# Hybrid decoder layer: cache copies paced through the program, stages reordered, cache keys loaded once in fp32

## The chip, the cores and the metric

The kernel runs on 8 cores of one Trainium2 chip, each with its own part of the work and none waiting for another. The metric is the device time in microseconds (us) of the slowest core, as the median of several runs. A core has TensorE (matmul), VectorE (DVE), ScalarE (ACT), GpSimd (POOL) and SyncE (SP); SP, ACT and POOL each issue DMA transfers from their own in-order instruction stream, and all transfers run on the core's 16 DMA engines.

## What is computed

One layer of a decoder step, for four prompts of 2048 positions and for 32 requests of four new tokens with a cache of 2048 past K and V rows each:

```python
h = rms_norm(x, norm_pre)
z = h @ w_in                 # q | k | v | gate_attn | conv a | conv b | gate_conv
att = attend(q, k, v)        # 12 heads x 128; keys at distances 0..128 step 1, ..512 step 4, ..2048 step 16
u = c_a * sigmoid(c_b)
c = silu(layer_norm(depthwise_conv31(concat(prefix, u))))
c = c @ conv_pw_w + conv_pw_b
mix = concat(att * silu(g_att), c * silu(g_conv))
x + rms_norm(mix @ w_out, norm_post)
new_kv_sample = concat(cache_kv, new_kv)[:, 4:]      # each request's cache, moved up by four rows
```

Further outputs are K and V of the prompts and the last rows of the conv inputs. `new_kv_sample` is mostly a copy: 4 requests per core, 2044 old rows of 12 KB each.

## The kernel before

Each core takes one half (1024 positions) of one prompt, with the 1024 positions ahead of it as context ("c" beside its own "o"), and four requests. Python first makes one list of steps, `S`; then every engine's program walks that list in order and issues what is its own of each step, waiting on semaphores. So the place of a step in the list is its place in the queues of all engines that take part in it.

The stages, by the list:

- 17 tiles of x are loaded (SP), normalised (ACT, DVE) and transposed (TensorE); `fill` says which projections of head pair 0 follow which tile. Weights come in units of 256 columns, 2 MB in fp32, cast to bf16 by the load (POOL), three at a time in `wbf`.
- For each of six head pairs, `weave(F, A)` mixes the projections `F` (gates of this pair, then Q, K of the next one) with the attention `A` of this pair, and `V_steps` finish the next pair's V. `KO`, `VO` and `KVS` evict through three staging tiles `st` (ACT, L1364, L1367), from which stores to the outputs go (ACT queue, L1412, L1416) and DVE casts to bf16. V goes through a DRAM scratch (`vscr`) and comes back in two other orders (`V<-vscr`, SP). The bias table of a head (`Tt`, SP) is loaded two heads ahead, once the table it replaces has been read.
- Pair 5 has the conv's input projections `conv_in` in `F`; for each of four channel groups `ccr` loads 30 cached rows (SP, L1105), which TensorE transposes (L1253).
- The gates of the conv (`CG`), then one weave of `M` (conv taps L1266, layer norm, pointwise product, output projection L1332 with residual and store) with `CS`, the cache attention: 28 K and V tiles of 128 rows (4 requests by 7), of which `ctrans` transposes K, `cscore` makes scores and `cvalue` sums V. K and V tiles are loaded with a cast to bf16 (POOL, L1733), three buffers each.
- The cache copy, `copy_some`: 64 DRAM-to-DRAM transfers of 128 rows (1536 KB, SP, L1092). `copy_some(4)` stands behind each pair's weave and `copy_some(5)` behind the V steps of the first five; the rest stands at the end of the list.

The layer norm `ln(ci)` does, for each of three position ranges, sums, mean, variance, square root, scaling and activation in one step, in that order on DVE and ACT.

Of the kernel before, what the change touches and what calls it, by code (L numbers as in the profile page):

```python
# [142 lines left out]
def build():  # L143
# [127 lines left out]
    d_k = [G(f"d_kc{i}", 16) for i in range(NKV)]  # L271
    d_v = [G(f"d_vc{i}", 16) for i in range(NKV)]
# [16 lines left out]
    S = []  # L289
# [13 lines left out]
    def weave(main, side):  # L303
        ia = 0
        for n, f in enumerate(main):
# [14 lines left out]
    units = []  # L320
    for p in range(6):
# [5 lines left out]
    def load_unit():  # L327
        if units:
# [6 lines left out]
    for _ in range(3):  # L335
        load_unit()
# [13 lines left out]
    def done_with(last):  # L350
        for _ in last:
            load_unit()
# [150 lines left out]
    def KVS(p, last=()):  # L503
        def f():
            wk, wv = U["k", p], U["v", p]
            s = project("kvs", "o", [(0, 16, wk, None, 1024), (256, 16, wv, None, 1024)], last=last and [wk], p=p)
# [3 lines left out]
            done_with(last and [wk])  # L510
# [34 lines left out]
    def BW(p, q):  # L545
        def f():
            s = add("bw", p=p, q=q, ready=(D[2 * p].vos[2 * q - 3] if q >= 2 else D[2 * p].vcs[2 * q]))
# [114 lines left out]
    fill = {4: [Q(0, 0)], 5: [Q(1, 0)], 6: [KO(0, 0)], 7: [KO(0, 1)], 8: [Q(0, 1), Q(1, 1)], 9: [QS(0), KO(0, 2)], 10: [KO(0, 3)],  # L662
            11: [KT(0), KT(1)], 12: [VO(0, 0)], 13: [KC(0, 0)], 14: [KC(1, 0)], 15: [VO(0, 1)], 16: [VO(0, 2)]}
    for it in range(NT + 2):
        if it < NT:
            x1(it)
        if 0 <= it - 1 < NT:
# [1148 lines left out]
```

## Time and profile before

| | before |
|---|---|
| median of three runs | 1537.75 us (1536.16 to 1542.93) |
| the profiled execution | 1526.35 us |
| its span on core 3, the slowest | 1524.5 us |
| spans of the eight cores | 1472.1 to 1524.5 us |
| TensorE matmul busy | 1050.5 us (69%) |
| DVE, ACT busy | 458.3 us (30%), 354.7 us (23%) |
| SP queue's transfers | 152.35 MB, 40.4% of 16 DMA engines' span |
| POOL queue's transfers | 62.40 MB, 28.1% |
| ACT queue's transfers | 21.39 MB, 4.5% |

Times are of one core from its first to its last instruction. Busy shares are averages over stages with different limits; a stage is read from its own stretch and from what ended the waits in it.

### The profile page before, as it was taken

What the parts mean: (1) busy time and instruction counts of PE and PEld (TensorE: products, weight loads), DVE (VectorE), ACT (ScalarE), POOL (GpSimd) and SP (SyncE); (2) the same over time, 40 slices, a digit from 0 to 9 for tenths busy, and PEclk for the clock granted to TensorE, in tenths of its full rate; (3) what the DMA queues carried; (4) which work ended last, traced back from release to release, by engine and by line L of the source; (5) the groups of instructions that cost most, each with busy time, mean ns of one, the idle gap of its engine ahead of it and who ended that gap; (6) DMA issues with size and microseconds to landing.
All of it is one profiled execution on the core that took longest, in us unless ns stands there. A gap on an engine that the chain in (4) does not pass through costs nothing.

```text
span 1524.5 us, 21690 instructions; the slowest of 8 cores (1472.1 to 1524.5 us)
## 1 busy us (share of the span) xinstructions
PE 1050.5 (69%) x8688; PEld 676.4 (44%) x8688; DVE 458.3 (30%) x619; ACT 354.7 (23%) x639; POOL 74.4 (5%) x143
## 2 busy tenths in 40 slices
PE   1789995795689659957978860997685279996000
PEld 1457574563456346736555630553353144442000
DVE  2551241333133214332224210345134523432000
ACT  3662331131123112221223110221123522221000
POOL 1000000000000000000000100001011011100000
PEclk9999998898889889988989985998799589998555
DMA  9663529597969695978697799573944277762999
GB/s 236 200 185 98 121 65 177 132 165 167 168 150 177 141 201 117 220 143 215 107 244 182 156 156 222 70 225 49 186 84 84 60 148 173 179 178 46 151 166 286
DMA packets 59749, 237.52 MB, mean 156 GB/s; under 512 B 5410, under 2 KB 31298, under 8 KB 52435
## 3 DMA queue, kind: packets, MB, share of 16 engines
q1 hardware_dynamic: 13859, 152.35, 40.4%
q0 software_dynamic: 19408, 62.40, 28.1%
q10 hardware_dynamic: 26384, 21.39, 4.5%
q8 instruction: 71, 1.16, 0.3%
q14 instruction: 27, 0.22, 0.1%
HBM read 270.82 MB, written 128.36 MB: 262 GB/s over the span
## 4 chain that ended last, share of the span: by engine, by line
PE 50%; DMA 21%; DVE 7%; ACT 5%; issue 4%; another core or an unknown queue 3%; ACTq 0%; DVEq 0%; SPq 0%; POOL 0%; POOLq 0%
PE bank L1142 18%; PE bank L1139 12%; PE bank L1332 8%; DMA kvs<-st 8%; DMA kvo<-st 6%; PE bank L1266 3%; DMA xt<-xo 2%; DMA kbs<-ckv 2%; PE bank L1187 2%; DMA vscr<-Vn 1%; DVE hb L1549 1%; DMA V<-vscr 1%; ACT junk L1393 1%; DVE ad L1599 1%
## 5 line engine op out<-in xcount | busy, mean ns | idle before, releaser
L1142 PE MATMUL bank<-hTo,wbf 128*128 128x512 bf16 (+1 forms) x1728 | 291.4, 319 | 48.5 <-ACT st L1364 47.7
L1139 PE MATMUL bank<-wbf,hTo 128*128 128x256 bf16 (+1 forms) x1728 | 206.1, 282 | 19.9 <-ACT kTn L1421 19.9
L1142 PEld LDWEIGHTS bank<-hTo,wbf 128*128 128x128 bf16 x1728 | 130.7, 99 | 183.1 <-issue 69.5
L1139 PEld LDWEIGHTS bank<-wbf,hTo 128*128 128x128 bf16 (+1 forms) x1728 | 170.7, 100 | 47.8 <-issue 21.1
L1139 PE MATMUL bank<-wbf,hTc 128*128 128x256 bf16 x768 | 94.7, 290 | 59.6 <-ACT st L1364 59.6
L1433 ACT ACTIVATE Pt<-bank 128x512 bf16<-128x512 f32 (+2 forms) x132 | 73.3, 559 | 226.8 <-DVE bank L1587 219.0
L1587 DVE SCALAR_TENSOR_TENSOR bank<-bank,Tt 128x512 f32<-128x512 f32 (+2 forms) x132 | 84.5, 647 | 115.7 <-PE bank L1166 69.8
L1139 PEld LDWEIGHTS bank<-wbf,hTc 128*128 128x128 bf16 x768 | 79.5, 104 | 74.3 <-issue 60.9
L1142 PE MATMUL bank<-hTc,wbf 128*128 128x512 bf16 x384 | 87.2, 381 | 0.0
L1599 DVE RECIPROCAL ad<-ad 128x256 f32<-128x256 f32 x48 | 83.0, 1738 | 0.0
L1364 ACT ACTIVATE st<-bank 128x512 f32<-128x512 f32 x48 | 28.7, 598 | 227.8 <-DMA kvs<-st 86.8
L1712 POOL DMA_DIRECT2D wbf<-win x60 | 31.9, 538 | 967.7 <-PE bank L1142 577.2
L1332 PE MATMUL bank<-hTc,mixT 128*128 128x512 bf16 (+1 forms) x288 | 72.4, 396 | 5.8 <-DVE mixT L1677 5.8
L1332 PE MATMUL bank<-hTo,mixT 128*128 128x512 bf16 (+1 forms) x288 | 69.5, 385 | 0.0
L1266 PE MATMUL bank<-upb,Dg 128*128 128x512 bf16 x248 | 62.2, 407 | 0.0
L1187 PE MATMUL bank<-Pt,onesb 128*128 128x128 bf16 (+1 forms) x360 | 55.7, 224 | 0.0
L1304 PE MATMUL bank<-qs_all,kts 128*128 128x4 bf16 x336 | 12.5, 165 | 62.5 <-DVE kts L1660 55.9
L1142 PEld LDWEIGHTS bank<-hTc,wbf 128*128 128x128 bf16 x384 | 37.1, 99 | 40.4 <-issue 0.7
L1684 DVE TENSOR_TENSOR yo<-bank,gpost 128x512 f32<-128x512 f32 (+1 forms) x36 | 24.8, 689 | 99.5 <-ACT junk_o L1478 92.8
L1499 DVE CAST Vn<-st 128x512 bf16<-128x512 f32 x24 | 10.3, 427 | 144.0 <-ACT st L1364 144.0
L1487 DVE SCALAR_TENSOR_TENSOR sg<-sg,bank 128x512 f32<-128x512 f32 x24 | 16.5, 688 | 115.1 <-ACT sg L1358 115.1
L1229 PE MATMUL bank<-identb,hb 128*128 128x128 bf16 (+1 forms) x272 | 22.3, 247 | 40.4 <-DVE hb L1549 40.4
(145 smaller groups left out, 1096.7 us busy)
## 6 DMA issues: line engine op xcount, KB each, us to landing
kvs<-ckv SPq DMA_DIRECT2D x60, 1536.0 KB, 34.0
wbf<-win POOLq DMA_DIRECT2D x60, 512.0 KB, 14.3
kvo<-st ACTq DMA_DIRECT2D x48, 256.0 KB, 3.7
kbs<-ckv POOLq DMA_DIRECT2D x28, 384.0 KB, 6.2
vbs<-ckv POOLq DMA_DIRECT2D x28, 384.0 KB, 8.6
xt<-xo SPq DMA_DIRECT2D x8, 1024.0 KB, 13.6
xt<-xc SPq DMA_DIRECT2D x8, 1024.0 KB, 7.1
xr<-xo SPq DMA_DIRECT2D x8, 1024.0 KB, 10.6
```

What stands on the lines that cost most here:

```text
L1139: ins = h.matmul(bk(s.b)[0:n, dst:dst + 256], src[:, k, t0:t0 + n], wbf[w.j][:, k, :], start=(k == 0), stop=(k == 15), skip_group_check=many)
L1142: ins = h.matmul(bk(s.b)[:, dst:dst + n], wbf[w.j][:, k, coff:coff + 128], src[:, k, t0:t0 + n], start=(k == 0), stop=(k == 15), skip_grou ...
L1187: ins_ = h.matmul(part(bk(b)), lhs, mov, start=(b not in begun), stop=True, skip_group_check=True)
L1229: ins = h.transpose(bkb(s.b + q)[:, kk * 128:kk * 128 + rows], hb[s.ti % 3][0:rows, 128 * k:128 * k + 128], identb[0:rows, 0:rows])
L1266: ins = h.matmul(bk(s.b), Dg[:, k, :], upb[s.cc][:, t0 + k:t0 + k + 512], start=(k == 0), stop=(k == 30))
L1332: ins = h.matmul(bk(s.b)[0:s.rows, :], mixT[:, c, t0:t0 + s.rows], wo[c // 8][:, c % 8, 512 * s.n4:512 * s.n4 + 512], start=(c == 0), stop ...
L1364: h.activation(st[s.i], bk(s.b), AF.Copy).then_inc(s.out[0], 1)
L1433: h.activation(Pt[s.pi][:, 0:n], bk(s.b)[:, 0:n], AF.Exp).then_inc(s.P[0], 1)
L1587: h.scalar_tensor_tensor(v, v, SCALE, t, ALU.mult, ALU.add).then_inc(s.bias[0], 1)
L1599: h.reciprocal(v, v).then_inc(s.out[0], 1)
L1684: h.tensor_tensor(yo[s.o.i][0:s.rows, 512 * s.n4:512 * s.n4 + 512], bk(s.b)[0:s.rows, :], gpost[0:s.rows, 512 * s.n4:512 * s.n4 + 512], AL ...
L1712: h.dma_start(out=wbf[s.j][:, 8 * q:8 * q + 8, :], in_=win_d[s.u, :, 2048 * q:2048 * q + 2048].rearrange("p (k c) -> p k c", k=8)).then_in ...
```

## The change

Five things are changed together.

- Copies: `weave` takes a `pace` and issues one copy after every fourth of its main steps in the six pairs, and after every sixth in the gates and in `M`. Nothing calls for copies between the weaves, and by count none is left at the end: 51 lie in the pairs, 2 in the gates, 11 in `M`.
- What is copied: K rows that the cache attention loads anyway are not copied from DRAM. The 64 transfers are now 48 of 8 blocks of 12 whole rows (1152 KB), 8 of V rows alone in groups of four (49 minus one groups, then 47), and 8 of 256 V rows (1536 KB).
- K tiles are loaded in fp32 (`ck`, two buffers), stored from there to the new cache (SP, `kstore`) and cast to bf16 by ScalarE (`kcast`) into the one tile `kbs`. V tiles have two buffers. A K buffer is loaded again once its store has landed and its cast is done.
- Order: in the start, weights are issued behind the third x tile, K and V ones first, and projections follow the x tiles earlier; `KT`, `KVS` and `KS` are spread among the V projections; `ccr` is loaded one channel group ahead; the layer norm is split into `ln_sums`, `ln_scale` and `ln_act`, each for all ranges before the next.
- `weave` takes weights, by which `CS` is spread over `M`: more of it beside the layer norm's scaling.

```diff
-    NKV = 3
-    kbs = [tile(f"kbs{i}", 1536, BF16, at=82880 + 3072 * i) for i in range(NKV)]
-    vbs = [tile(f"vbs{i}", 1536, BF16, at=92096 + 3072 * i) for i in range(NKV)]
+    ck = [tile(f"ck{i}", 1536, at=82880 + 6144 * i) for i in range(2)]
+    kbs = tile("kbs", 1536, BF16, at=95168)
+    vbs = [tile(f"vbs{i}", 1536, BF16, at=a) for i, a in enumerate((98240, 40640))]
...
+    paced = [0]
+
+    def weave(main, side, pace, weights=None):
+
+        weights = weights or [1] * len(main)
+        ia, had, whole = 0, 0, sum(weights)
+        for f, w in zip(main, weights):
             f()
-            while ia < (n + 1) * len(side) // max(len(main), 1):
+            had += w
+            while ia < int(had * len(side) / whole + 1e-6):
                 side[ia]()
                 ia += 1
+            paced[0] += 1
+            if paced[0] % pace == 0:
+                copy_some(1)
+        for f in side[ia:]:
+            f()
...
+    units = [("q", 0, 0), ("k", 0, 6), ("v", 0, 12), ("g", 0, 18)]
+    for p in range(1, 6):
         units += [("q", p, p), ("k", p, 6 + p), ("v", p, 12 + p), ("g", p, 18 + p)]
     units += [("cb", 0, 26), ("ca", 0, 24), ("cb", 1, 27), ("ca", 1, 25), ("cg", 0, 28), ("cg", 1, 29)]
...
+    slot_idle = [True] * 3
+
+    def load_units(after=()):
+        while units and slot_idle[(wring.i + 1) % 3]:
             name, p, u = units.pop(0)
             j, need = wring.next()
-            w = add("w", j=j, u=u, need=need)
+            slot_idle[j] = False
...
+    def first_units(after):
+        load_units(after)
+        S[-3:] = [U["k", 0], U["v", 0], U["q", 0]]
...
-        return [VO(p, 0), VO(p, 1), VO(p, 2), BW(p, 2), VO(p, 3), VC(p, 3), BW(p, 3), VC(p, 2), VC(p, 1), BW(p, 1),
-                VC(p, 0, True), BW(p, 0)]
+        return [KT(2 * p), VO(p, 0), KT(2 * p + 1), VO(p, 1), KVS(p, True), VO(p, 2), BW(p, 2), KS(p), VO(p, 3), VC(p, 3), BW(p, 3),
+                VC(p, 2), VC(p, 1), BW(p, 1), VC(p, 0, True), BW(p, 0)]
...
-    bg = [(b, r0, min(128, 2044 - r0)) for b in range(4) for r0 in range(0, 2044, 128)]
+    bg = [(b, 16 * g0 + 4, 0, [[16 * 3072, 8], [1, 12 * 3072]]) for b in range(4) for g0 in range(0, 96, 8)]
+    bg += [(b, 16 * g0, 1536, [[16 * 3072, ng], [3072, 4], [1, 1536]]) for b in range(4) for g0, ng in ((1, 48), (49, 47))]
+    bg += [(b, r0, 1536, [[3072, 256], [1, 1536]]) for b in range(4) for r0 in (1536, 1792)]
...
+    fill = {2: [KO(0, 0)], 3: [VO(0, 0)], 4: [KO(0, 1), VO(0, 1)], 5: [Q(0, 0)], 6: [KO(0, 2), Q(1, 0)], 7: [VO(0, 2)],
+            8: [KO(0, 3), VO(0, 3)], 9: [BW(0, 2), Q(0, 1)], 10: [BW(0, 3), Q(1, 1), QS(0)], 11: [KT(0), KVS(0)], 12: [VC(0, 0), KT(1)],
+            13: [KC(0, 0), KS(0)], 14: [VC(0, 1), KC(1, 0)], 15: [VC(0, 2)], 16: []}
...
+        def rows_load(cc):
+            s = add("ccrload", cc=cc, after=ccr_free + C_free)
+            ccr_in[cc] = s.load = d_ccr.next()
...
-            weave(F, A)
-            copy_some(4)
-            weave([KT(2 * n), KT(2 * n + 1), KVS(n, True), KS(n)] + V_steps(n), after_A)
+            weave(F, A, 4)
+            weave(V_steps(n), after_A, 4)
             flush()
-            copy_some(5)
...
+    def kload(ci):
+
+        if ci < 28:
+            c = C[ci] = Step("ctile", b=CT[ci][0], ct=CT[ci][1])
+            c.i, need = kring.next()
+            add("kload", c=c, need=need, after=ck_after)
+            c.k = d_k[c.i].next()
+            t = add("kstore", c=c)
+            t.done = c.stored = d_ks[c.i].next()
+
+    def vload(ci):
+        if ci < 28:
+            c = C[ci]
+            c.vi, need = vring.next()
+            add("vload", c=c, need=need, after=ck_after + tail_end)
+            c.v = d_v[c.vi].next()
+
...
+    def kcast(ci):
+        def f():
+            nonlocal kbs_free
+            c = C[ci]
+            s = add("kcast", c=c, after=kbs_free + ck_after)
+            c.kb = s.out = a_kbs.next()
+            kring.freed[c.i] = (c.stored, s.out)
+            kload(ci + 2)
+        return f
...
+    weights = [0.8] * len(M)
+    M += [ln_sums(0), ln_sums(1), ln_sums(2), ln_scale(0), ln_scale(1), ln_scale(2)]
+    weights += [0, 0, 4, 3, 3, 1]
+    for ci in range(3):
+        M += [ln_act(ci, cc) for cc in range(4)]
+        weights += [1 if ci < 2 else 0] * 4
     M += [pwise(oc, ci) for ci in range(3) for oc in range(4)]
+    weights += [0.5] * 12
     M.append(out_begin)
+    weights.append(0)
     M += [out_bank(tt, n4) for tt in range(8) for n4 in range(4)]
-    weave(M, CS)
+    weights += [1] * 32
+    weave(M, CS, 6, weights)
     for n4 in range(4):
         out_bank(8, n4)()
     copy_some(len(bg))
-    outs = [d_kvs, d_cc, d_convl, d_convs, *d_st, *d_yo]
...
-                b, r0, nr = s.at
-                h.dma_start(out=kvs_d[b, r0:r0 + nr, :], in_=ckv_d[b, 4 + r0:4 + r0 + nr, :]).then_inc(s.done[0], 16)
+                b, r0, c0, shape = s.at
+                h.dma_start(out=bass.AP(kvs_d.tensor, (b * 2048 + r0 - 4) * 3072 + c0, shape),
+                            in_=bass.AP(ckv_d.tensor, (b * 2048 + r0) * 3072 + c0, shape)).then_inc(s.done[0], 16)
+            elif s.kind == "kstore":
+                c = s.c
+                e.wait_ge(c.k)
+                if c.ct < 3:
+                    g0 = 1 if c.ct == 0 else 0
+                    dst = bass.AP(kvs_d.tensor, (c.b * 2048 + 512 * c.ct + 16 * g0 - 4) * 3072, [[16 * 3072, 32 - g0], [3072, 4], [1, 1536]])
+                    h.dma_start(out=dst, in_=ck[c.i][4 * g0:128, :]).then_inc(s.done[0], 16)
+                else:
+                    r0 = 1536 + 128 * (c.ct - 3) - 4
+                    h.dma_start(out=kvs_d[c.b, r0:r0 + 128, 0:1536], in_=ck[c.i]).then_inc(s.done[0], 16)
             elif s.kind == "v2":
                 e.wait_ge(s.vw)
...
+            elif s.kind == "kcast":
+                e.wait_all(s.after)
+                e.wait_ge(s.c.k)
+                h.activation(kbs, ck[s.c.i], AF.Copy).then_inc(s.out[0], 1)
```

## Rows read from the trace of the kernel before

**Rows 1.** The page, part 2: the span in 40 slices, TensorE, its granted clock, and DMA.

```profile
PE   1789995795689659957978860997685279996000
...
PEclk9999998898889889988989985998799589998555
DMA  9663529597969695978697799573944277762999
```

**Rows 2.** Busy us (instructions) of PE, PEld, DVE, ACT, POOL by stage; clock, DMA share, GB/s.

```profile
51.00:167.00 116.00, 104.00 (x862) 72.49 (x861) 45.71 (x54) 54.41 (x80) 3.16 (x6) 0.97 0.56 149
...
380.00:529.00 149.00, 114.04 (x928) 79.43 (x926) 44.34 (x53) 32.25 (x59) 4.21 (x8) 0.89 0.80 159
...
892.00:1020.00 128.00, 74.17 (x659) 43.00 (x657) 30.00 (x52) 15.96 (x37) 3.20 (x6) 0.79 0.82 171
1020.00:1054.00 34.00, 29.72 (x196) 14.33 (x192) 17.99 (x21) 6.18 (x14) 0.77 (x2) 0.97 0.25 52
1054.00:1165.00 111.00, 81.35 (x814) 45.77 (x815) 32.87 (x53) 26.15 (x48) 16.73 (x30) 0.86 0.74 131
1165.00:1237.00 72.00, 25.50 (x291) 15.58 (x287) 37.52 (x57) 31.36 (x45) 6.40 (x12) 0.64 0.39 81
1237.00:1404.00 167.00, 148.48 (x1046) 73.24 (x1046) 52.57 (x92) 37.96 (x96) 14.73 (x27) 0.95 0.62 145
1404.00:1525.00 121.00, 0.00 (x0) 0.00 (x0) 2.34 (x1) 0.00 (x0) 0.15 (x1) 0.51 0.94 196
```

**Rows 3.** Timeline of SP's queue at the end: start, us, line, transfers.

```profile
1406.82 0.34 SPq L1123 DMA_DIRECT2D ys<-yo  x1
1407.21 13.81 SPq L1092 DMA_DIRECT2D kvs<-ckv  x15
```

**Rows 4.** Chain that ended last, in order of time, one pair: start, us, what.

```profile
397.13 27.80 DMA kvs<-st
...
488.64 23.96 DMA kvo<-st
```

**Rows 5.** Timeline of SP's queue, the same pair.

```profile
380.45 3.95 SPq L1092 DMA_DIRECT2D kvs<-ckv  x4
441.76 0.39 SPq L1097 DMA_DIRECT2D V<-vscr  x1
453.77 0.33 SPq L1101 DMA_DIRECT2D V<-vscr  x1
454.16 4.84 SPq L1092 DMA_DIRECT2D kvs<-ckv  x5
```

**Rows 6.** Waits: engine line, released by, us in total, times, longest.

```profile
ACT st L1364 <- DMA kvs<-st: 86.8, 5, 23.9
...
ACT st L1364 <- DMA kvo<-st: 79.0, 9, 18.7
...
PE bank L1253 <- DMA ccr<-cconv: 49.2, 1, 49.2
...
PE bank L1294 <- DMA kbs<-ckv: 28.3, 4, 13.4
```

**Rows 7.** The start: two lines of the chain, and a group of instructions by line.

```profile
3.56 21.69 DMA xt<-xo
...
51.08 5.51 PE bank L1142 x16
...
L1393 ACT ACTIVATE junk<-xt 128x2048 bf16<-128x2048 f32 (+1 forms) x17 | 32.4, 1908 | 18.9 <-DMA xt<-xo 18.9
```

**Rows 8.** DMA: packets by size, and some issues by kind: KB each, us to landing.

```profile
DMA packets 59749, 237.52 MB, mean 156 GB/s; under 512 B 5410, under 2 KB 31298, under 8 KB 52435
...
kbs<-ckv POOLq DMA_DIRECT2D x28, 384.0 KB, 6.2
...
ccr<-cconv SPq DMA_DIRECT2D x4, 60.0 KB, 8.9
...
kvs<-st ACTq DMA_DIRECT2D x12, 16.0 KB
...
cprow<-cpar SPq DMA_DIRECT2D x1, 70.0 KB
...
convs<-utail SPq DMA_DIRECT2D x4, 8.0 KB
convl<-utail SPq DMA_DIRECT2D x1, 60.0 KB, 5.1
```

**Rows 9.** Landing times, us: stores of y, then all transfers of the staging tiles.

```profile
L1123 SPq DMA_DIRECT2D y<-yo x8: 343/344/344, 1261.5 to 1384.4; - x8
...
DMA to landing us min/median/max: 4.9/8.6/10.6
...
DMA to landing us min/median/max: 2.2/3.7/26.1
```

More of the change, by code:

```diff
@@ L270, in build @@
     d_vw, d_vx, d_v2, d_v3 = (G("d_" + n, 16) for n in "vw vx v2 v3".split())
-    d_k = [G(f"d_kc{i}", 16) for i in range(NKV)]
-    d_v = [G(f"d_vc{i}", 16) for i in range(NKV)]
+    d_k = [G(f"d_kc{i}", 16) for i in range(2)]
+    d_ks = [G(f"d_kst{i}", 16) for i in range(2)]
+    d_v = [G(f"d_vc{i}", 16) for i in range(2)]
+    a_kbs = G("a_kbs")
     d_wo = [G(f"d_wo{i}", 16) for i in range(2)]
@@ L325, in build @@
     U = {}
-    def load_unit():
-        if units:
+    slot_idle = [True] * 3
+    def load_units(after=()):
+        while units and slot_idle[(wring.i + 1) % 3]:
             name, p, u = units.pop(0)
             j, need = wring.next()
-            w = add("w", j=j, u=u, need=need)
+            slot_idle[j] = False
+            w = Step("w", j=j, u=u, need=need + after)
             w.ready = [g.next() for g in d_w[j]]
             U[name, p] = w
-    for _ in range(3):
-        load_unit()
+            S.append(w)
+    def first_units(after):
+        load_units(after)
+        S[-3:] = [U["k", 0], U["v", 0], U["q", 0]]
     pj = Ring(2)
@@ L350, in done_with @@
     def done_with(last):
-        for _ in last:
-            load_unit()
+        for w in last:
+            slot_idle[w.j] = True
+        load_units()
     tiles = [("o", 128 * i, 128) for i in range(8)] + [("s", 0, 16)] + [("c", 128 * i, 128) for i in range(8)]
@@ L505, in f @@
             wk, wv = U["k", p], U["v", p]
-            s = project("kvs", "o", [(0, 16, wk, None, 1024), (256, 16, wv, None, 1024)], last=last and [wk], p=p)
+            s = project("kvs", "o", [(0, 16, wk, None, 1024), (256, 16, wv, None, 1024)], last=[wk] if last else [], p=p)
             staged(s, ksb_free)
@@ L509, in f @@
             D[2 * p].ks = s.cast
-            done_with(last and [wk])
+            done_with([wk] if last else [])
         return f
@@ L666, in build @@
             x1(it)
+            if it == 2:
+                first_units((X[2].load,))
         if 0 <= it - 1 < NT:
@@ L740, in f @@
                 b, _ = pj.next()
-                s = add("ccr", cc=cc, b=b, after=ccr_free + C_free)
-                s.load = d_ccr.next()
+                s = add("ccr", cc=cc, b=b)
+                s.load = ccr_in[cc]
                 s.pe = pe_ccr.next()
@@ L766, in build @@
     th_out = {}
+    ccr_in = {}
     uf_free = ()
@@ L816, in build @@
     F = [CG(oc, c) for oc in range(4) for c in range(3)]
-    weave(F, later)
+    weave(F, later, 6)
     mix_end = (v_mix.now(), v_an.now(), a_ad.now(), v_rec.now())
@@ L895, in sums @@
             s.sd = a_lsd.next()
-            s.rstd = v_rstd.next()
             s.need = bank(b, s.mean)
@@ L899, in sums, with ln_scale, f, ln_act @@
             s.xa = v_xa.next()
-            s.xn = v_xn.next()
-            s.ca = []
-            s.t = []
-            s.y4 = []
-            s.tfree = []
-            for cc in range(4):
-                s.tfree.append(t_free[cc % 2])
-                s.t.append(a_t.next())
-                s.y4.append(a_y4.next())
-                s.ca.append(v_ca.next())
-                t_free[cc % 2] = (s.ca[-1],)
-            s.conv = pe_conv.now()
-            s.q1all = v_q1.now()
-            ca_done[ci] = s.ca[-1]
-        return sums
+        return f
+    def ln_scale(ci):
+        def f():
+            s = add("lnscale", ci=ci, x=LN[ci])
+            s.rstd = v_rstd.next()
+            LN[ci].xn = s.xn = v_xn.next()
+        return f
+    def ln_act(ci, cc):
+        def f():
+            s = add("lnact", ci=ci, cc=cc, xn=LN[ci].xn, tfree=t_free[cc % 2], conv=pe_conv.now(), q1all=v_q1.now())
+            s.t = a_t.next()
+            s.y4 = a_y4.next()
+            s.ca = ca_done[ci] = v_ca.next()
+            t_free[cc % 2] = (s.ca,)
+        return f
     t_free = [(), ()]
@@ L935, in build, with f @@
     ck_after = att_end + mix_end
-    def cload(b, ct):
-        s = Step("ctile", b=b, ct=ct)
-        s.i, need = kring.next()
-        vring.next()
-        t = add("cload", c=s, need=need + vring.freed[s.i], after=ck_after)
-        s.k, s.v = d_k[s.i].next(), d_v[s.i].next()
-        return s
+    def kload(ci):
[13 more added lines that the diff above has]
+    def kcast(ci):
+        def f():
+            nonlocal kbs_free
[4 more added lines that the diff above has]
+            kload(ci + 2)
+        return f
     CT = [(b, ct) for b in range(4) for ct in range(7)]
@@ L1054, in out_bank @@
         return f
-    for ci in range(NKV):
-        C[ci] = cload(*CT[ci])
+    tail_end = (cv.done[0], cv.done[1])
+    for ci in range(2):
+        kload(ci)
+        vload(ci)
     w = add("wo", half=1, after=cg_end)
@@ L1102, in sync_program @@
                             in_=bass.AP(scr_d.tensor, s.p * 2048 * 256, [[4096, 128], [1, 4096]])).then_inc(s.done[0], 16)
-            elif s.kind == "ccr":
+            elif s.kind == "ccrload":
                 e.wait_all(s.after)
```

101 lines of the change are left out of this document (53 added, 48 removed).

## The prediction, made before the changed kernel was run

> **What bounds the kernel now.** I read the stages first, then what ended the waits inside them. The slices and the table by stage [rows 1, 2] show TensorE busy at a high clock in most stages and three kinds of holes. The largest is the end: from 1404 to 1525 us no matmul runs, the DMA engines are busy 0.94 of the time, and the SP queue's timeline [rows 3] shows why: 15 of the 64 DRAM-to-DRAM cache copies are issued only at 1407.21, behind the last output. They take 1524.5 - 1407.2 = 117 us, so 7.8 us each, or 7.4 us of all 16 DMA engines.
>
> The second kind lies in the attention, in each of the five pairs that still prepare a next one. The stretch 380 to 529 has 114 us of matmuls in 149 us at clock 0.89 [rows 2]. The chain puts 27.80 us of it on `kvs<-st` and 23.96 us on `kvo<-st` [rows 4]: small stores from the staging tiles, of 16 and 256 KB. Just before each, SP had issued 4 and 5 copies in one go [rows 5]. ScalarE can't evict into a staging tile whose store hasn't landed (86.8 and 79.0 us over the kernel), and the 60 KB load of `ccr` was once 49.2 us late behind 5 copies [rows 6].
>
> The third is the layer norm, 1165 to 1237: 25.5 us of matmuls in 72 us at clock 0.64, DMA at 0.39 [rows 2]. The output stage, 148 us busy in 167 at 0.95, is bound by TensorE itself.
>
> **Start.** The weights of three units are now issued behind x tile 2. In the trace the chain sits 21.69 us on an x load that shares the DMA engines with them, and the first projection runs at 51.08 us [rows 7]. Three x tiles alone, 3 MB, land in half that; the first unit follows. The projections can begin near 28 us; what they then have to do is the same (104 us between 51 and 167, [rows 2]). Bounds: 0, if x tiles become the limit, and 23 us. I take **-20 us**: the attention starts at 147 instead of 167.
>
> **Pairs 0 to 4.** Before, 167 to 892, or 145 us each. By count, the new pacing gives 34 steps per pair, so 8.5 copies of 1152 KB in place of 9 of 1536. SP issues ahead of time until it meets a wait, so program order alone doesn't pace; its waits are the two bias-table loads of a pair and the two loads of V. Between them stand 2 to 3 copies, then 3 ahead of the V2 load, instead of 4 and 5. The bursts get shorter, not single. With three staging tiles filled some 3.5 us apart, most of a 12 to 18 us burst is covered by the matmuls between. Without the two waits the stretch 380 to 529 has 149 - 28 - 24 = 97 us of TensorE; allowing the slow clock after what stays, 97 to 105. What is late next is the DMA: 0.80 x 149 = 119 us per pair, of which 9 x 7.4 = 66 are copies and 53 other transfers.
>
> Here the form of the new copies counts. The page says that only 5410 packets are under 512 B [rows 8]. All payload packets of this program are of 512 B or more, so these are the completions, one per transfer and DMA engine it runs on. There are 136 transfers on SP, 90 on ACT and 125 on POOL (31 kinds, of which five stand in the rows): 351 x 16 = 5616. The 206 missing are exactly those of the transfers whose outermost dimension has no factor 16: `kvs<-st` (4 requests by 4 rows: 4 engines, 12 missing, 12 times = 144), `convs<-utail` (4 rows: 4 x 12 = 48), `cprow` (35 rows: 7 engines, 9), `ccr` and `convl` (30 rows: 15 engines, 4 + 1). So a transfer runs on as many engines, up to 16, as divide its outermost counts. The Trainium skill, "DMA: Bandwidth & Descriptors", section "Why a DMA increments its semaphore by 16 and not by 1", states the same: the largest k up to 16 that divides the slowest dimension of both patterns. By that rule, the trace agrees to the packet.
>
> By these counts the first 48 new copies (8 blocks of 12 rows) run on **8 engines**. Of the eight that follow, the four with 47 groups of 4 rows run on **one engine**, and so do the four K stores of a request's first tile (31 groups against 124 partitions).
>
> An 8-engine copy: if memory is the limit, 1152/1536 x 7.4 = 5.5 us; if each engine is, twice that, 11. The 1 MB y store landed in 4.9 us at best and a small store in 2.2 [rows 9], so 64 KB per engine in 2.7 us, 24 GB/s per engine, while the copies at the end run at 13 (96 KB per 7.4 us): with all 16 at it memory is the limit, with 8 the engine nearly is. 144 KB at 24 GB/s is 6.1 us; I take 6.5. Per pair on the eight busy engines: 8.5 x 6.5 + 53 = 108. I take **110 us a pair**, 5 x 35 = 175 us less: the last pair starts at 697.
>
> **Last pair.** 128 us before, 49 of them the wait for `ccr` [rows 2, 6]. The load is now issued a step group ahead, and three copies at most stand before it. Floor 79 us of TensorE; the weights and w_out with nine copies ask more of the DMA. I take 100, so the conv gates start at **797**, against 1020 before.
>
> **From the gates to the outputs.** Before 1020 to 1237, 217 us, 28 of it waits for K loads and 46 without matmuls in the layer norm [rows 2, 6]. Eleven copies, two of them on one engine, come in here, one more of that kind (the 52nd) lies in the gates, and the 50th still runs. SP has to push all K stores through the same queue. One-engine copy: 47 x 4 x 6 KB = 1.155 MB, at 24 GB/s 48 us, at 13 GB/s 87; I take 50. One-engine K store, 0.762 MB: 31 to 57; I take 31, as it reads from SBUF like the row. The other K stores are 2 us.
>
> K has two fp32 buffers. A buffer's next load needs its store landed; POOL waits for that with the V loads and w_out behind it, SP waits for each load to land before it issues the store with all later copies and x and y transfers behind, and ScalarE, which now casts (1536 of the 2048 columns of a 1.91 us pass [rows 7], so 1.4 us, 28 times = 40 us, hidden beside a ScalarE that is under half busy), waits for the load with the evictions behind it. Followed along engine 0, in us from the gates' start: the 50th copy ends at 25, the 52nd at about 83 with the K and V loads sharing; the store of tile 0 lands at 134 (half of w_out, 8 MB in fp32, shares), so tile 2 is in at 142, where TensorE wants it near 58. The 54th copy ends at 200, tile 6 is in at 211; the 56th at 268, then the one-engine store of tile 7 at 303, tile 9 at 311. The conv, over at 145 before, ends near 312. In the layer norm and pointwise part the reordering would give some 25 us of its 72, but 8.4 tiles are woven in; at (8 us load [rows 8] + 10 us store among copies)/2 = 9 they take 76, and the store of tile 14 adds 25: 101 us. The outputs start at **413**. Bounds: 217 - 25 = 192 where nothing shares, 520 with 87 and 57 us.
>
> **Outputs and end.** 167 us, plus 10 for tile 21, whose store is one-engine where the tiles are some 15 us apart; then 5 for the last y store; no copy is left. The sum: 797 + 413 + 177 + 5 = 1392 of span. The execution shown took 1.85 us more than its span, and the median of the runs lies 11 us over it (1537.75 against 1526.35): **1405 us**.
>
> **The rivals.**
> A. The transfers do spread over 16 engines (the program as built cuts these patterns otherwise). For it: the contiguous copies of before are spread. Against: the 206 packets. Then a pair takes 105, the gates start near 762; up to the outputs 17 tiles at 8 us, 13 copies and w_out ask about 250 us of DMA, and the total is 762 + 270 + 172 + 5 + 13 = 1225.
> B. Slower: the 8-engine copies cost 11 us, each engine moving no more than the 13 GB/s of the end. A pair is then 8.5 x 11 + 53 = 147, as long as before, the last 115; the gates start at 997 and the end is 997 + 595 + 13 = 1605. It decides from 9.4 us a copy on (133 us a pair), where all that the end gives back is eaten. Against it: 24 GB/s per engine in the rows.
> C. The change doesn't pace: three copies in a burst stall the stores as four did, a pair stays at 135, total 1530.
> D. One-engine transfers at the loaded rate, 75 and 45 us: seven ahead of the outputs add about 115: 1510.
>
> **How the numbers follow.** Forecast 0.72; A 0.13; B 0.05; C 0.03; D 0.07, half of it above the time before. The range: the lower end takes the better ends of the pairs (103) and of the one-engine transfers, 1280; the upper their worse halves, 1490. A lies below, B and most of C and D above. 0.5% is about what a measurement of this kernel can tell from no change. Faster 0.88, within it 0.03, slower 0.09.
>
> **What would show it.** Right: no matmul-free end; `kvs<-st` and `kvo<-st` nearly gone from ScalarE's waits, pairs of 110 us; a DMA share near 0.6 to 0.7 although something waits for DMA, as other engines idle; landings of `kvs<-ckv` with maxima over 50 us, and `kvs` from the K tile over 30 us; TensorE and ScalarE waiting for K loads in the conv, POOL for K stores; the completions short of 16 per transfer by 8 for 48 copies and 15 for eight transfers. Wrong: an output stage that starts under 250 us after the gates (A), pairs over 130 us (B, C).

## The result: slower, and the profile after

| | before, same chip | changed |
|---|---|---|
| median | 1536.95 us (1532.57 to 1542.93, 4 runs) | 1619.9 us (1610.0 to 1622.85, 4 runs) |
| ratio to before | | 1.0526 [1.0467, 1.0584] |
| the profiled execution | 1526.35 us | 1621.4 us |
| its span, slowest core | 1524.5 us | 1619.5 us |

The forecast was 1405 us with a range up to 1490. The kernel is 5.3% slower: outside the range, on the other side.

All runs are compared by one table of stages. Its borders are issues in the timeline of SP's queue: the loads of V (L1173) that close the start and each pair, and `tsamp` (L1185), the first transfer of the gates. A "pair" is a fifth of the time from the first to the sixth such V load. Some kernels had executions in which the cores of one die showed a lower clock and took several per cent longer; times and ratios below are from the others.

| | forecast | before | changed | forecast missed by |
|---|---|---|---|---|
| start | 147 | 167.0 | 163.3 | +16 |
| one pair (five of them) | 110 | 145.0 | 136.2 | 5 x 26.2 = +131 |
| last pair | 100 | 130.1 | 143.6 | +44 |
| gates to end | 595 | 502.7 (117 of it the tail of copies) | 631.5 | +36.5 |
| span | 1392 | 1524.5 | 1619.5 | +227.5 |

The page of the changed kernel, part 1 (TensorE alone), part 2 (40 slices) and part 3:

```profile
PE 1063.0 (66%) x8688; PEld 682.0 (42%) x8688; DVE 456.5 (28%) x619; ACT 385.5 (24%) x663; POOL 74.5 (5%) x143
...
PE   2889986984987898598795292532535122457696
...
PEclk9899997997999899799898596765867555678798
DMA  8764744846556465474589632543340694897791
...
DMA packets 65934, 248.54 MB, mean 153 GB/s; under 512 B 5354, under 2 KB 31242, under 8 KB 59515
```

Against [rows 1] the empty slices at the end are gone, but a long valley stands in the third quarter, with the clock at 5 to 8 tenths, and the DMA engines mostly at 2 to 6 tenths in its first part. The stages there, in the columns of [rows 2]:

```profile
302.00:431.00 129.00, 100.97 (x826) 72.13 (x824) 39.89 (x45) 27.79 (x50) 3.19 (x6) 0.91 0.59 152
...
844.00:988.00 144.00, 86.96 (x712) 48.34 (x709) 31.37 (x53) 18.08 (x40) 3.96 (x7) 0.79 0.63 132
988.00:1045.00 57.00, 21.50 (x128) 9.83 (x128) 19.28 (x20) 3.21 (x8) 4.95 (x8) 0.68 0.32 86
1045.00:1195.00 150.00, 50.86 (x457) 28.60 (x458) 17.77 (x24) 23.30 (x32) 5.34 (x10) 0.65 0.45 122
1195.00:1285.00 90.00, 32.87 (x254) 16.01 (x252) 9.73 (x20) 11.10 (x18) 3.21 (x6) 0.67 0.29 84
1285.00:1434.00 149.00, 48.26 (x481) 30.40 (x482) 40.27 (x69) 46.42 (x66) 9.67 (x18) 0.57 0.79 192
1434.00:1619.00 185.00, 137.77 (x957) 66.84 (x954) 52.42 (x89) 47.61 (x99) 14.77 (x27) 0.87 0.70 203
```

From 988 to 1434 TensorE is mostly idle: 153 us of matmuls in 446 us (21.50 + 50.86 + 32.87 + 48.26), with DMA down to 0.29 while everything waits for DMA. That is what few DMA engines at work look like in a mean over 16. What ended the waits, in the form of [rows 6]:

```profile
POOL ck L1817 <- DMA kvs<-ck: 412.4, 20, 77.7
ACT kbs L1539 <- DMA ck<-ckv: 233.3, 12, 62.5
...
ACT st L1436 <- DMA kvo<-st: 122.2, 10, 22.3
...
PE bank L1391 <- DMA vbs<-ckv: 118.8, 10, 36.0
```

POOL waits 412 us for K stores before it may load the next K tile, and ScalarE, which casts, 233 us for K loads, up to 62.5 us at a time with its evictions behind. `kvs<-st` (86.8 us before) is gone from the list, but `kvo<-st` has grown from 79.0 to 122.2 us. SP's own queue, in the columns of [rows 3]:

```profile
225.75 2.38 SPq L1153 DMA_DIRECT2D kvs<-ckv  x3
...
359.97 3.39 SPq L1153 DMA_DIRECT2D kvs<-ckv  x4
...
944.23 36.59 SPq L1153 DMA_DIRECT2D kvs<-ckv  x2
...
988.02 0.37 SPq L1185 DMA_DIRECT2D tsamp<-tsb  x1
...
988.89 40.83 SPq L1153 DMA_DIRECT2D kvs<-ckv  x2
1045.33 76.42 SPq L1161 DMA_DIRECT2D kvs<-ck  x3
...
1195.24 61.81 SPq L1161 DMA_DIRECT2D kvs<-ck  x2
```

The copies of a pair still go out in bursts of three and four. From 944 on some groups take 37 to 76 us. Part of that is waiting inside the group; but the issue of a single copy can also hold the queue, as the group of the L1153 transfers (duration min/median/max in ns) shows:

```profile
L1153 SPq DMA_DIRECT2D kvs<-ckv x64: 511/696/37096, 163.8 to 1435.2; - x64
```

The copies that hold it are not the one-engine ones but those right behind them. The 50th copy (47 groups, one engine) is issued at 944.23 in 0.7 us; the 51st (48 groups, 16 engines) then holds the queue from 944.98 for 35.84 us. The 52nd, again on one engine, takes 3.7 us, and the 53rd 37.1. How long the one-engine copy itself runs, the SP queue's packets between 990 and 1030 show (packets, MB, share of 16 engines):

```profile
q1 hardware_dynamic: 357, 1.34, 8.3%
```

0.083 x 16 x 40 = 53 us of one engine's time for 1.34 MB is 25 GB/s, so some 46 us for the 1.155 MB: the forecast's 50 was about right.

The chain that ended last, in the columns of [rows 4], at the places that matter:

```profile
22.01 25.55 DMA wbf<-win
47.70 5.28 PE bank L1211 x24
...
236.60 22.91 DMA kvo<-st
...
370.82 28.62 DMA kvo<-st
...
944.98 35.84 SPq L1153
...
1135.61 48.55 DMA kvs<-ck
...
1337.90 35.61 DMA kvs<-ck
```

The K store of 1135.61 is one of the ordinary form (L1164), issued behind the 54th copy, which runs on one engine: a store on 16 engines also lands late behind a one-engine copy.

Each `kvo<-st` in the chain stands right behind a burst: three copies issued at 225.75 and a store that lands at 236.60 + 22.91 = 259.51; four issued at 359.97 and a store at 399.44. If the copies filled all of that time, they would cost 11.3 and 9.9 us each; these are upper bounds, as other transfers share the engines. The SP queue's packets between 225 and 262 give less:

```profile
q1 hardware_dynamic: 240, 4.03, 36.5%
```

0.365 x 16 x 37 = 216 us of engine time for 4.03 MB, 3.54 of them the three copies, is 18.7 GB/s per engine. By this estimate each of the eight engines needs 7.9 us for its 144 KB of a copy. The packets of the copies say about the same: the 1152 of 48 KB took 2.34 us in the mean, three per engine and copy, so 7.0 us; and from the first to the last packet of each burst, the 42 copies issued in the pairs took 8.0 us each, 20 to 25 us for a burst of three and 28 to 34 for one of four. The forecast had 6.5 us, and bursts of 12 to 18.

### The profile page after: what moved, and what is told of

It reads as the page before. It is cut to its first block, busy times and chain, and to the rows that moved or that the text cites. A ratio compares the mean times of both kernels' runs of the same rounds, so it can differ in the third digit from the quotient of the medians.

```text
span 1619.5 us, 21864 instructions; the slowest of 8 cores (1554.4 to 1619.5 us)
## 1 busy us (share of the span) xinstructions
PE 1063.0 (66%) x8688; PEld 682.0 (42%) x8688; DVE 456.5 (28%) x619; ACT 385.5 (24%) x663; POOL 74.5 (5%) x143
## 2 busy tenths in 40 slices
DMA packets 65934, 248.54 MB, mean 153 GB/s; under 512 B 5354, under 2 KB 31242, under 8 KB 59515
## 4 chain that ended last, share of the span: by engine, by line
DMA 44%; PE 31%; another core or an unknown queue 11%; DVE 5%; SPq 3%; issue 3%; ACT 2%; POOL 1%; ACTq 0%; DVEq 0%; POOLq 0%
DMA kvo<-st 12%; PE bank L1211 11%; PE bank L1214 11%; DMA kvs<-ck 10%; DMA ck<-ckv 7%; PE bank L1404 5%; DMA vscr<-Vn 5%; DMA ccr<-cconv 3%; SPq L1153 2%; DMA V<-vscr 2%; DMA wbf<-win 2%; DMA y<-yo 1%; PE bank L1259 1%; DMA lmt<-lm 1%
## 5 line engine op out<-in xcount | busy, mean ns | idle before, releaser
L1211 PE MATMUL bank<-wbf,hTo 128*128 128x256 bf16 (+1 forms) x1728 | 212.4, 285 | 81.8 <-ACT st L1436 76.1
L1539 ACT ACTIVATE kbs<-ck 128x1536 bf16<-128x1536 f32 x28 | 41.5, 1482 | 233.3 <-DMA ck<-ckv 233.3
L1391 PE MATMUL bank<-pts,vbs 128*128 128x4 bf16 x336 | 12.6, 165 | 118.8 <-DMA vbs<-ckv 118.8
L1211 PE MATMUL bank<-wbf,hTc 128*128 128x256 bf16 x768 | 87.8, 277 | 1.7 <-ACT kTn L1493 1.7
L1366 PE MATMUL bank<-identb,kbs 128*128 128x128 bf16 x336 | 30.7, 258 | 77.8 <-ACT kbs L1539 77.8
L1404 PE MATMUL bank<-hTc,mixT 128*128 128x512 bf16 (+1 forms) x288 | 76.8, 415 | 5.8 <-DVE mixT L1761 5.8
L1436 ACT ACTIVATE st<-bank 128x512 f32<-128x512 f32 x48 | 28.6, 597 | 183.0 <-DMA kvo<-st 122.2
L1391 PEld LDWEIGHTS bank<-pts,vbs 128*128 128x128 bf16 x336 | 11.5, 99 | 121.8 <-issue 119.9
L1366 PEld LDWEIGHTS bank<-identb,kbs 128*128 128x128 bf16 x336 | 26.4, 117 | 82.7 <-issue 79.8
```

Source lines behind the costliest of these rows:

```text
L1211: ins = h.matmul(bk(s.b)[0:n, dst:dst + 256], src[:, k, t0:t0 + n], wbf[w.j][:, k, :], start=(k == 0), stop=(k == 15), skip_group_check=many)
L1366: ins = h.transpose(bkb(4 + q)[:, 128 * hh:128 * hh + 128], kbs[:, 128 * hd:128 * hd + 128], identb)
L1404: ins = h.matmul(bk(s.b)[0:s.rows, :], mixT[:, c, t0:t0 + s.rows], wo[c // 8][:, c % 8, 512 * s.n4:512 * s.n4 + 512], start=(c == 0), stop ...
L1539: h.activation(kbs, ck[s.c.i], AF.Copy).then_inc(s.out[0], 1)
```

## The experiments

Line numbers in experiments on the changed kernel are its own or shifted by one or two. All spans are of the profiled execution's slowest core.

| kernel | median, us | ratio to before | span | pair | last pair | gates to end |
|---|---|---|---|---|---|---|
| changed | 1619.9 | 1.0526 [1.0467, 1.0584] | 1619.5 | 136.2 | 143.6 | 631.5 |
| e1 one-engine transfers split | 1428.38 | 0.9368 [0.9329, 0.9408] | 1428.1 | 135.0 | 123.8 | 466.7 |
| e12 of these, only the copies | 1487.1 | 0.9732 [0.9634, 0.9831] | 1484.7 | 134.1 | 121.0 | 528.9 |
| e2 all copies on 15 or 16 engines | 1359.5 | 0.8912 [0.8852, 0.8971] | 1356.9 | 123.9 | 112.1 | 462.6 |
| e3 the same in pieces of 6 KB | 1345.4 | 0.8839 [0.8781, 0.8897] | 1343.9 | 123.2 | 110.7 | 457.4 |
| e5 e2, copies gated | 1326.4 | 0.8718 [0.8619, 0.8817] | 1323.5 | 117.6 | 112.2 | 460.8 |
| e6 e2 without copies in the pairs | 1275.9 | 0.8376 [0.8303, 0.8449] | 1274.1 | 111.4 | 85.0 | 469.9 |
| e9 e5 without copies behind | 1245.21 | 0.8149 [0.8066, 0.8233] | 1244.9 | 119.1 | 110.7 | 375.7 |
| e10 e5 without K stores | 1295.01 | 0.8475 [0.8389, 0.8561] | 1294.4 | 118.3 | 118.3 | 422.8 |
| e11 e5, all copies in the pairs | 1338.5 | 0.8754 [0.8686, 0.8821] | 1347.0 | 133.7 | 128.0 | 380.6 |
| e4 before, small pieces | 1603.6 | 1.0512 [1.0475, 1.0549] | 1595.3 | 145.9 | 147.9 | 551.5 |
| e7 before, copies spread | 1501.5 | 0.9869 [0.9750, 0.9988] | 1497.8 | 142.3 | 155.6 | 462.2 |
| e8 e7, copies gated | 1468.0 | 1468.0/1525.3 = 0.962, no interval | 1467.4 | 133.8 | 152.6 | 478.7 |

Kernels whose programs are the same in a stage show how far two profiles of it differ. Pairs 0 to 4 are the same in the changed kernel, e1 and e12 (136.2, 135.0, 134.1), and in e5, e9 and e10 (117.6, 119.1, 118.3). The last pair, the same in e5, e9 and e10, took 112.2, 110.7 and 118.3 us. So about 2 us of a pair and 8 of the last pair are no more than that.

### e1: only the one-engine transfers change their form

```diff
-    bg += [... for b in range(4) for g0, ng in ((1, 48), (49, 47))]
+    bg += [... for b in range(4) for g0, ng in ((1, 48), (49, 32), (81, 15))]
...
-                    g0 = 1 if c.ct == 0 else 0
-                    dst = ... [[16 * 3072, 32 - g0], [3072, 4], [1, 1536]]
+                    for g0, ng in (((1, 16), (17, 15)) if c.ct == 0 else ((0, 32),)):
+                        dst = ... [[16 * 3072, ng], [3072, 4], [1, 1536]]
```

> The changed kernel, but no transfer is left whose outermost count has no factor in common with 16: the V copies of 47 groups go as 32 and 15, the first tile's K store as 16 and 15 groups. Theory 1 (those eight transfers ran on one DMA engine each and held the K chain, the SP queue and the stores behind it from the gates on): the stretch from the gates to the end, 631 us in the changed kernel, falls by 150 to 200, the span to 1420 to 1470; completions under 512 B rise by 120 plus the 8 new transfers' own. Rival 2 (the K chain of two fp32 buffers is slow by itself, load then store then load, whatever the engines): the stretch stays above 570 and the span above 1560. Pairs stay at 136 us under both.

Eight transfers are each cut in two, the same bytes go to the same places, and the span falls by 191 us: 165 from the gates on, 20 in the last pair, and 6 in pairs 0 to 4, where the program is the same. No copy's issue takes over 2.3 us now. Waits of this kernel:

```profile
POOL ck L1817 <- DMA kvs<-ck: 215.1, 16, 32.2
...
ACT st L1436 <- DMA kvo<-st: 118.1, 10, 21.2
...
ACT kbs L1539 <- DMA ck<-ckv: 65.9, 7, 25.8
```

The waits for K stores are halved and those of the cast are down by 167 us, while `kvo<-st` stands as it was. So most of the valley was the eight one-engine transfers, and the pairs have another cause.

### e12: of e1, only the copies

```diff
-    ... for g0, ng in ((1, 48), (49, 47))]
+    ... for g0, ng in ((1, 48), (49, 32), (81, 15))]
```

> The changed kernel with only the four one-engine V copies split (32 and 15 groups); the four one-engine K stores stay, so do the 8-engine copies. Splitting both gave 164 us in the stretch from the gates on (631 to 467) and 20 in the last pair. By the bytes the copies hold engine 0 for 4 x 48 us and the stores for 4 x 31: the stretch here should be 520 to 540 us and the total 1480 to 1510. If the queue held by the copies was all of it, the total is below 1450; if the K stores were all of it, above 1570.

Gates to end 528.9: the four copies with 47 groups cost 631.5 - 528.9 = 103 us there, and the four stores with 31 groups, which e1 splits too, the other 62. POOL's wait for K stores is 311.5 us, between the 412.4 of the changed kernel and the 215.1 of e1. The last pair, 121.0, goes with the copies.

### e2 and e3: the 48 copies on 16 engines, in large and small pieces

```diff
-    bg = [(b, 16 * g0 + 4, 0, [[16 * 3072, 8], [1, 12 * 3072]]) for b in range(4) for g0 in range(0, 96, 8)]
+    # e2: 16 blocks of 6 whole rows
+    bg = [(b, 16 * g0 + r, 0, [[16 * 3072, 16], [1, 6 * 3072]]) for b in range(4) for g0 in range(0, 96, 16) for r in (4, 10)]
+    # e3: 16 blocks of 12 half rows
+    bg = [(b, 16 * g0 + 4, c0, [[16 * 3072, 16], [3072, 12], [1, 1536]]) for b in range(4) for g0 in range(0, 96, 16) for c0 in (0, 1536)]
```

> The kernel before this one, and the 48 copies of whole rows also on 16 engines: 16 blocks of 6 rows, still 1152 KB and 48 transfers, in pieces of 36 KB. Theory 3 (what stalls the staging stores in the pairs is that a large piece of a copy holds a DMA engine 2 to 4 us per turn while a store has 16 pieces of 1 KB per engine to get through, so a store waits until the burst of copies is over): no better than 8 engines, pairs 130 to 140 us. Rival 4 (the eight busy engines are the bound, and 16 engines free them): pairs fall to 105 to 115 us and the span by over 100 us against the kernel with only the one-engine transfers split.

> As the kernel before this one, but the 48 copies in pieces of 6 KB: 16 groups of 12 rows, one half (K or V) of each row, again 1152 KB and 48 transfers. Theory 3 (size of the pieces): ScalarE's waits for kvo<-st, 122 us in the changed kernel, fall below 30, pairs to 105 to 115 us, span under 1330. Rival 4: the same as with large pieces. Rival 5 (bursts of three copies fill the DMA for their length whatever their pieces): waits stay above 80 us.

The same 1152 KB per copy on twice the engines: a pair goes from 135.0 to 123.9 us (e2), the last pair from 123.8 to 112.1, and 71 us of the span go. The wait for the stores, in e2:

```profile
ACT st L1436 <- DMA kvo<-st: 54.7, 7, 15.3
```

More than half of e1's 118.1 us is gone, and the longest fell from 21.2 to 15.3. e3 is 13 us shorter than e2 in the span, yet its waits for these stores are longer, 69.6 us in ten waits; the intervals of the two ratios overlap. How large the pieces are makes little difference in this kernel. Neither theory came out in full: the pairs fell, but to 123.9 and not to 105 to 115 us, and the waits stayed between the two ranges expected for e3. What the form changes shows in the packets: the 42 copies issued in the pairs take 5.4 us each from first to last packet of a burst in e2, against 8.0 in the changed kernel, so every burst is over sooner.

### e4: small pieces in the kernel before

```diff
-    bg = [(b, r0, min(128, 2044 - r0)) for b in range(4) for r0 in range(0, 2044, 128)]
+    bg = [(b, r0, min(256, 2044 - r0), c0) for b in range(4) for r0 in range(0, 2044, 256) for c0 in (0, 1536)]
...
```

> The kernel before, one edit: its 64 copies take one half of 256 rows instead of whole 128 rows, so pieces of 6 KB instead of 48 KB, same bytes, same places, same bursts of 4 and 5. Theory 3: ScalarE's waits for kvs<-st and kvo<-st (86.8 and 79.0 us) fall below 60 in all, the pairs from 145 to 115 to 125 us, the total to 1370 to 1430 us, and the end without matmuls stays at about 115 us. Rival 5 (the bursts themselves): nothing moves by more than 2%.

This was to show whether long pieces (48 KB and more per engine) are what keeps stores waiting. Waits, and the copies at the end of SP's timeline:

```profile
ACT st L1364 <- DMA kvo<-st: 102.1, 9, 14.2
...
ACT st L1364 <- DMA kvs<-st: 45.1, 5, 11.0
```

```profile
1455.88 93.59 SPq L1092 DMA_DIRECT2D kvs<-ckv  x15
```

The waits went from 79.0 + 86.8 [rows 6] to 102.1 + 45.1 us, the pairs stayed at 145.9, and the 15 copies at the end, of the same bytes, take 1595.3 - 1455.9 = 139 us where they took 117. The theory of the piece size falls: in this kernel small pieces are dearer, where in e3 they were not. That the kernel would become 5% slower, neither expectation had. The Trainium skill, "DMA: Bandwidth & Descriptors", section "Queues, rings and completion order", says that a DMA engine takes turns among its queues packet by packet, by which a small store should slip in sooner between short pieces. Here `kvs<-st` did (longest wait 11.0 us for 23.9) and `kvo<-st` in sum did not; no time came of it.

### e5: the copies gated by TensorE's progress

```diff
-                add("copy", at=bg.pop(0), done=d_kvs.next())
+                add("copy", at=bg.pop(0), gate=pe_proj.now(), done=d_kvs.next())
...
                 b, r0, c0, shape = s.at
+                e.wait_ge(s.gate)
```

> The kernel with all transfers on 16 or 15 engines (large pieces), and one wait added ahead of each copy on SP: for the last projection that stands before it in the list. So no burst: a copy is issued when TensorE is there. Bursts theory (what is left over 105 us in a pair is stores waiting behind 2 to 4 copies at once): ScalarE's waits for kvo<-st fall from 55 to below 25, pairs from 124 to 112 or less, the total to 1290 to 1320. Rival (the DMA has no room left in a pair, whenever the copies come): pairs 120 to 126, total within 1% of 1360.

SP waits ahead of each copy until TensorE has done the projections that stand before it in the list, which makes the pacing true in time and not only in order. Waits, SP's timeline, and two stages of e5:

```profile
ACT st L1437 <- DMA kvo<-st: 19.3, 4, 10.6
```

```profile
415.93 30.36 SPq L1154 DMA_DIRECT2D kvs<-ckv  x3
```

```profile
276.00:390.00 114.00, 101.34 (x840) 72.95 (x837) 42.23 (x50) 29.40 (x54) 4.23 (x8) 0.94 0.83 184
863.00:1100.00 237.00, 149.20 (x1328) 83.34 (x1327) 86.39 (x130) 83.25 (x122) 23.23 (x43) 0.77 0.84 202
```

Three copies now go out over 30 us, not 2.4; the wait for the stores is nearly gone; a pair takes 117.6 us, where at most 112 was expected. This is the fastest version that does all of the work, 13% below before and 2.4% below e2. From the gates on DMA is at 0.84, so the volume moved there now counts; e9 and e10 test it.

### e6: e2 without the copies of the pairs

```diff
-                add("copy", at=bg.pop(0), done=d_kvs.next())
+                at = bg.pop(0)
+                if len(bg) < 17:
+                    add("copy", at=at, done=d_kvs.next())
```

> The same kernel without gates, and the 51 copies that stand in the six pairs left out (so most rows of the new cache are not written); the 17 from the gates on stay. If the copies are all that keeps a pair above TensorE's own time, pairs take 100 to 106 us and the last pair 85 to 95. If they stay at 115 or more, something else (the V round trip through DRAM, the weights, the clock) makes them long. The stretch from the gates on stays within 15 us of 463.

Its stages, one pair and the last:

```profile
162.00:272.00 110.00, 105.22 (x903) 75.22 (x902) 42.90 (x50) 30.50 (x56) 4.22 (x8) 0.98 0.42 101
...
719.00:804.00 85.00, 79.60 (x738) 46.59 (x736) 30.95 (x54) 18.36 (x42) 3.50 (x7) 0.98 0.55 102
```

With no copy at all a pair takes 111.4 us, 105 of them matmuls at clock 0.98; 100 to 106 was expected. The forecast's 110 with 8.5 copies was below this floor. The last pair's floor is 85. After e5 the copies still cost 6 us a pair and 27 in the last.

### e7 and e8: the kernel before with its copies spread, then gated

```diff
-            weave(F, A)
-            copy_some(4)
+            weave(F, A, 4)
...
-            copy_some(5)
...
-    weave(M, CS)
+    weave(M, CS, 6)
```

(The other weaves get their pace likewise. e8 adds the two lines of e5.)

> The kernel before with one part of the change: its own 64 copies (1536 KB, 16 engines, 48 KB pieces) spread one by one over the list as in the changed kernel, none behind the last output. No K path, no reordering. Theory: the 115 us without matmuls at the end go, 11 copies of 7.4 us in the conv and layer norm cost back 30 to 60; bursts of 2 to 4 instead of 4 and 5 give little, pairs 138 to 145; total 1440 to 1480. Rival (memory bound already): the total stays within 2% of before, as the conv and output stages lengthen by as much as the end gives.

> As the kernel before this one, with the wait for the last projection ahead of each copy. Bursts theory: pairs fall to 120 to 128 us, waits for kvs<-st and kvo<-st from some 160 to below 70, total 60 to 90 us under the ungated one. Rival (volume): the same as ungated within 1%.

The pacing by itself, with contiguous copies, all K rows copied and the old order of stages, takes 27 us of span, and 1.3% by the ratio, less than expected: the 117 us without matmuls go, and 77 of them come back behind the gates (386 to 462.2), 25 in the last pair, while the pairs give 2.6 us each. Gated, a pair falls by a further 8.5 us to 133.8, again less than expected (120 to 128). In e8 TensorE waits longest for K loads (28.3 us before) and for `ccr` (49.2 before), whose load stands behind the gated copies in SP's queue:

```profile
PE bank L1297 <- DMA kbs<-ckv: 115.6, 7, 45.4
PE bank L1256 <- DMA ccr<-cconv: 66.6, 4, 38.8
```

Fully spread but with the old order, gating gives 1468; with the K rows read once and the loads moved ahead, e5 gives 1326. What each of these is worth by itself, no run separates.

### e9 and e10: what the part from the gates on pays for

```diff
+                # e9, from e5: copies of the gates and of M left out
+                at = bg.pop(0)
+                if len(bg) >= 17:
+                    add("copy", ...)
...
-            t = add("kstore", c=c)
-            t.done = c.stored = ...
+            # e10, from e5
+            c.stored = c.k
```

> The gated kernel with the 17 copies that stand from the conv gates on left out (their V rows are not written); the 51 in the pairs stay. In the gated kernel the stretch from the gates to the end takes 461 us, against 386 in the kernel before without its end of copies. Volume theory: the copies are 16 MB of the 75 us more, the stretch falls to 400 to 425. Chain theory (K load, store, load in two buffers): it stays above 440.

> The gated kernel with the 28 K stores left out (the K rows of the cache tiles are not written), a K buffer being free once it is cast; all copies stay. Chain theory: POOL's waits for kvs<-ck (213 us) are gone and the stretch from the gates on falls from 461 to 390 to 415. Volume theory: 21 MB less of traffic give some 30 us, the stretch stays at 420 to 440.

Gates to end is 460.8 us in e5. Without the copies there it is 375.7 (85 us less), without the 28 K stores 422.8 (38 less, near the 420 to 440 expected from the volume alone). For the copies, volume alone was expected to leave 400 to 425; they cost more than that. One stage of e9, the outputs:

```profile
1100.00:1245.00 145.00, 124.33 (x892) 61.93 (x904) 49.96 (x84) 43.90 (x93) 12.62 (x23) 0.95 0.71 219
```

The clock is back at 0.95 of full speed there. The two together were not left out in one run, so whether they add isn't known.

### e11: all copies into the pairs

```diff
-            weave(F, A, 4)
+            weave(F, A, 3)
...
-            weave(V_steps(n), after_A, 4)
+            weave(V_steps(n), after_A, 3)
```

> The gated kernel with one copy after every third step of the pairs in place of every fourth, so all 68 lie in the pairs and none behind the gates; nothing is left out. If the pairs still have room, they lengthen from 118 to 120 to 125 us and the stretch from the gates falls by what the kernel without those copies shows; total 1280 to 1315 us. If the DMA has no room in the pairs, they take the 1/3 more as 8 us each and the total stays at 1325 to 1340.

```profile
ACT st L1437 <- DMA kvo<-st: 96.2, 9, 26.3
```

The part behind the gates falls by 80 us, to 380.6, nearly as low as in e9. The pairs give it all back, 16.1 us each and 15.8 in the last pair, twice the 8 expected if they had no room; the waits for the stores are at 96.2 us again, gate or not. Eight of these copies cost a pair 6 us (e5 against e6), eleven 22.

## Why the forecast was wrong, step by step

**Start, -20 us forecast, -4 found.** The projections were to begin near 28 us. The first eight matmuls of a projection ran at 30.91, but then the chain has 25.55 us on the weights (`wbf<-win`), and the steady projections begin at 47.70, 3 us ahead of [rows 7]. The x load was no longer what came last, but the weight units issued behind the third tile were; that they share the DMA engines with x is argued, no run tested it.

**Pairs, 110 us forecast, 136.2 found: the step that failed most, +131 us.** The forecast took a pair to be as long as its eight busiest DMA engines are busy, 108 us, with the bursts of copies hidden behind matmuls. Three errors lie in that. First, the floor: the 97 to 105 us came from one stretch of before less its two waits; without any copy the pair takes 111.4 (e6), more than the 110 with copies. Second, and the step that failed, "most of a 12 to 18 us burst is covered": the bursts were of three and four copies and lasted 20 to 34 us, and ScalarE stood up to 22.3 us waiting for a store behind them. The experiments follow this wait. It is 118.1 us over the kernel in e1, 54.7 with the copies on 16 engines (e2) and 19.3 with them gated (e5), and the pairs fall with it, by 11.1 and 6.3 us each. Third, the price of a copy on 8 engines, 6.5 us: its packets took 7.0 to 8.0. The 24 GB/s per engine came from a y store out of SBUF; the packets between 225 and 262 ran at 18.7. At 8.0 us the forecast's own sum gives 8.5 x 8.0 + 53 = 121, so the price is the smaller part of the 26 us, and rival B (11 us a copy, the eight engines as the bound) is not what happened; that its total of 1605 lies near 1619.9 is luck. Rival C, three copies in a burst that stall the stores as four did, had the pair at 135 and describes it best; it was given 0.03.

The parts of a pair: over the floor of 111.4 us, 6.2 that gated copies still cost, 6.3 for bursts of copies on 16 engines, 11.1 for their 8-engine form, and 1.2 between e1 and the changed kernel, which run the same program here. The 11.1 us hold both the longer bursts and the busier engines; copies on 8 engines were never run gated, so how they divide is open.

**Last pair, 100 us forecast, 143.6 found, +44.** The earlier `ccr` load was taken to cure it. The chain still has `ccr` twice (17.44 and 36.46 us) and then 35.84 us on SP's queue itself, held by the copy behind the first one-engine copy. I had priced the one-engine copies from the gates on, where they end, and not where they are issued: SP stood still ahead of the gates with its other transfers behind it. e1 gives 20 us back, e2 12 more (two profiles of this stage can differ by 8), and without copies it takes 85.0.

**From the gates on, 595 us forecast, 631.5 found, +36.5.** Here the mechanism was right: one-engine transfers (four copies, four K stores), a chain from K store to K load to cast, with POOL, ScalarE and TensorE waiting. The outputs start 1434 - 988 = 446 us after the gates, forecast 413. e1 and e12 show the cause by undoing it, 103 us for the copies and 62 more for the stores. The forecast had the other K stores at 2 us; behind a one-engine copy one of them took 48.55. The outputs took 185, forecast 182.

**Right.** No matmul-free end. The count of engines per transfer: the changed program has 379 transfers, 379 x 16 = 6064, less 206 as before, less 48 x 8 and 8 x 15, is 5354, and the page says "under 512 B 5354". By the same count e1 must have 5594 and e2 5978; both do. The Trainium skill, "DMA: Bandwidth & Descriptors", section "Why a DMA increments its semaphore by 16 and not by 1", has this rule (the largest number up to 16 that divides the slowest dimension of both sides), and all three traces agree to the packet. DMA share near 0.6 while engines wait for DMA: 0.58 to 0.63 in the pairs.

**The sign.** The form of the transfers was read rightly before the run, and the one-engine copy priced about rightly. What was wrong is what the copies cost where TensorE is busy: 25 us over the floor in each pair. Against before, the kernel loses 129 us from the gates on (92 forecast) and 13 in the last pair (a gain of 30 forecast); to pay for that it gains 44 in the pairs, where the forecast had 175, and 4 in the start, where it had 20. The same program with these transfers in a form that spreads, and gated, is 13% faster than before.

**Two sums in the rivals.** Rival A's terms, 762 + 270 + 172 + 5 + 13, add up to 1222 and not 1225, and D's 115 us on top of 1405 to 1520 and not 1510. Neither changes the forecast.

## What to carry to other kernels

Make the outermost dimension of every transfer that SP or ACT issues divisible by 16, and cut a remainder (47 into 32 and 15) instead of sending it as one: 62 to 103 us hung on four transfers each. Price a background copy not only by the time that it takes on the DMA engines, but by the longest burst of copies that a small, urgent store can meet. Copies woven into a list by order alone go out in bursts, as a queue runs ahead until it meets a wait; a wait on the busy engine's progress spreads them, as long as nothing urgent stands behind it in the same queue.

## What the runs showed of the hardware that I had not expected

Issuing can block: most copies occupy SP's queue for 0.7 us, but two on 16 engines, each right behind a one-engine copy, held it for 35.8 and 37.1 us, and the chain that ended last runs through the first. In e1, without one-engine copies, the longest was 2.2 us. One DMA engine working nearly alone moved 25 GB/s between DRAM and DRAM, where each of 16 moved 13 in the copies at the end of the kernel before. Small pieces did not reliably free a store, and made the 15 copies at the end of that kernel slower, 139 against 117 us in pieces of 6 KB; among the copies of the changed kernel they cost nothing (e3 against e2). And a share of DMA near 0.3 in the mean of 16 engines went with the longest DMA waits of the program.
